# A backbone layer on one core: the scan's values and transposed operands by whole-array transpositions, new state and output in one 64x128 tile product per operand

### What is the reference?

```python
def rwkv7_scan(inputs, s0):
    def step(s, inp):
        r_t, w_t, k_t, v_t, kk_t, a_t = inp
        sa = jnp.einsum('bhvk,bhk->bhv', s, -kk_t)
        s = (s * w_t[:, :, None, :] + sa[..., None] * (kk_t * a_t)[:, :, None, :]
             + v_t[..., None] * k_t[:, :, None, :])
        return s, jnp.einsum('bhvk,bhk->bhv', s, r_t)
    xs = tuple(jnp.moveaxis(z.astype(jnp.float32), 1, 0) for z in inputs)
    s_last, y = lax.scan(step, s0, xs)
    return jnp.moveaxis(y, 0, 1), s_last
...
for d in range(N_DIR):
    s0 = jnp.zeros((b, RWKV_HEADS, RWKV_HEAD_DIM, RWKV_HEAD_DIM), jnp.float32)
    yc, s_ctx = rwkv7_scan(tuple(in_dir(z, d) for z in in_c), s0)
    yl, _ = rwkv7_scan(tuple(in_dir(z, d) for z in in_l), s_ctx)
```

### Which lines change?

- `joint` is gone. Products B of both pairs come first, one pair after the other, then K of both; each has its two heads in the two quadrants of equal halves, with A and Q side by side as the 128 moving columns. L stands alone in the same two quadrants.
- V, tB and tK are made by transpositions of 128x128, four per pair and operand, in place of products with a unit matrix. They read a copy of the operands in which a chunk's parity selects the half of the partitions and the two heads stand side by side.
- Transposed operands and masked products are kept next to each other (tK with Lk, tB with Lb). One product of 64 rows and 128 columns gives the contribution to the new state (upper half of the output) and to the output y (lower half); steps S and Y become one, of 12 products per pair and chunk where there were 20.
- ScalarE no longer multiplies the old state by the decay; VectorE adds the old state to the sum (one addition for each head of a pair) and then multiplies both by the decay in one operation, in place of two fused ones.
- The layout in memory, its stores and its loads change accordingly: loads into the interleaved buffers are in pieces of 256 bytes.

```diff
-                    sp.dma_start(place(i, d)[:, G:OPS], o[:, d, :]).then_inc(s_o, 16)
+                    slots = place(i, d)[:, 0:10 * G].rearrange("p (x d t) -> p x d t", d=2, t=G)[:, 1:5, d, :]
+                    sp.dma_start(slots, o[:, d, 0:O_PEND].rearrange("p (x t) -> p x t", t=G)).then_inc(s_o, 16)
+                    sp.dma_start(place(i, d)[:, 10 * G + 4 * d:10 * G + 4 * d + 4], o[:, d, O_PEND:]).then_inc(s_o, 16)
...
+        sums = [n.ps(f"sums{u}", [P, 2, 512]) for u in U]
+        bank = [[sums[u][:, x, :] for x in range(2)] + [pair[u][:, x, :] for x in range(2)] for u in U]
...
-                src = env["ops"][:, it]
+                by_chunk = lambda v: v.rearrange("p (k t) -> p k t", t=HD)
                 for u in U:
+                    src = env["ops"][u, it]
                     if own:
-                        sp.dma_start(aq[u][:, it % 2, :, :], src[u][:, :, 2 * G:4 * G + 4]).then_inc(s_aq[u][it % 2], 16)
+                        for x in range(2):
+                            sp.dma_start(aq[u][:, it % 2, :, x, :], by_chunk(src[:, (6 + 2 * x) * G:(8 + 2 * x) * G])).then_inc(s_aq[u][it % 2], 16)
+                        sp.dma_start(till_end[u][:, it % 2, :], src[:, 10 * G:OPS]).then_inc(s_aq[u][it % 2], 16)
                     if rest:
-                        sp.dma_start(ob[u][:, :, :], src[u][:, :, 4 * G + 4:OPS]).then_inc(s_ob[u], 16)
-                        sp.dma_start(over[u][0:HD, :, :], src[u][HD:P, :, 0:4 * G]).then_inc(s_over0[u], 16)
-                        sp.dma_start(over[u][HD:P, :, :], src[u][0:HD, :, 0:4 * G]).then_inc(s_over1[u], 16)
+                        sp.dma_start(kb[u][:, :, :].rearrange("p x t -> p (x t)"), src[:, 2 * G:6 * G]).then_inc(s_kb[u], 16)
+                        for r, part in enumerate(HALVES):
+                            for h, head in enumerate(HALVES):
+                                sp.dma_start(xp[u][part, :, h, :], by_chunk(src[head, 0:6 * G])[:, r::2, :]).then_inc(s_xp[u], 16)
...
-            def of_ops(x, b, first):
-                return lambda h, k: (x if b is None else x[:, b])[h, k // 4, first + (k % 4) * HD:first + (k % 4 + 1) * HD]
-
             def of(x):
                 return lambda h, k: blocks(x)[h, k, :]
 
-            unit = lambda h, k: stack[h, :]
-
-            def one(u, to, lhs, rhs, across, k):
-                for h, other in zip(HALVES, HALVES[::-1]):
-                    mm = nc.tensor.matmul(bank[u][to][other if across else h, k * HD:(k + 1) * HD], lhs(h, k), rhs(h, k), start=True, stop=True)
-                return mm
-
-            def two(u, first, second):
+            def decayed(u, a):
+                it, b, half = a
+                pe.wait_ge(s_aq[u][b], half * 48 + 48)
+                pe.wait_ge(s_kb[u], 16 * it + 16)
+                DV[u].wait(pe, "W5", it - 1)
                 for k in range(8):
-                    mm0 = one(u, *first[1:], False, k)
-                    mm1 = one(u, *second[1:], True, k)
-                PE[u].did(first[0], mm0)
-                PE[u].did(second[0], mm1)
-
-            def side_by_side(u, k, lhs, rhs, first, across):
-                d, c = k // 4, k % 4
-                for h, other in zip(HALVES, HALVES[::-1]):
-                    moving = rhs[h, d, first:first + 2 * G].rearrange("p (x t) -> p x t", x=2)[:, :, c * HD:(c + 1) * HD]
-                    to = bank[u][2 + d][other if across else h, 2 * c * HD:2 * (c + 1) * HD].rearrange("p (x f) -> p x f", x=2)
-                    mm = nc.tensor.matmul(to, lhs(h, k), moving, start=True, stop=True)
-                return mm
-
-            def joint(r, a):
-                it, b, half = a
-                uB, uK = (0, 1) if r == 1 else (1, 0)
-                for u in U:
-                    if r == 1:
+                    for h in HALVES:
+                        mm = nc.tensor.matmul(bank[u][2][h, k * HD:(k + 1) * HD], aq[u][h, b, k, 0, :],
+                                              kb[u][h, 2 + k // 4, k % 4 * HD:(k % 4 + 1) * HD], start=True, stop=True)
+                PE[u].did("L", mm)
+
+            def turned(u, name, v, to):
+                for x in range(4):
+                    src = xp[u][:, 4 * v + x, :, :].rearrange("p h t -> p (h t)")
+                    mm = nc.tensor.transpose(bank[u][to][:, x * P:(x + 1) * P], src, env["ident"])
+                PE[u].did(name, mm)
+
+            def side_by_side(u, name, first, a):
+                for k in range(8):
+                    d, c = k // 4, k % 4
+                    for h in HALVES:
+                        moving = aq[u][h, a[1], k, :, :].rearrange("p x t -> p (x t)")
+                        mm = nc.tensor.matmul(bank[u][2 + d][h, c * P:(c + 1) * P], kb[u][h, first + d, c * HD:(c + 1) * HD], moving, start=True, stop=True)
+                PE[u].did(name, mm)
+
+            def begin(r, a):
+                it = a[0]
+                if r == 0:
+                    for u in U:
+                        decayed(u, a)
+                    for u in U:
+                        pe.wait_ge(s_xp[u], 64 * it + 64)
+                        turned(u, "V", 0, 3)
+                elif r == 1:
+                    for u in U:
                         AC[u].wait(pe, "V", it)
-                    else:
-                        DV[u].wait(pe, EVICTED[FIRST_OF[u][0]][1] + "1", it)
-                for k in range(8):
-                    mmB = side_by_side(uB, k, of_ops(ob[uB], None, 0), aq[uB][:, b], 0, False)
-                    mmK = side_by_side(uK, k, of_ops(over[uK], None, G), over[uK], 2 * G, True)
-                PE[uB].did("B", mmB)
-                PE[uK].did("K", mmK)
-
-            def begin(u, r, a):
-                it, b, half = a
-                oA, oB = of_ops(aq[u], b, 0), of_ops(ob[u], None, 0)
-                xV, xK = (of_ops(over[u], None, k * G) for k in range(2))
-                if r == 0:
-                    pe.wait_ge(s_aq[u][b], half * 16 + 16)
-                    pe.wait_ge(s_ob[u], 16 * it + 16)
-                    pe.wait_ge(s_over0[u], 16 * it + 16)
-                    pe.wait_ge(s_over1[u], 16 * it + 16)
-                    DV[u].wait(pe, "W5", it - 1)
-                    two(u, ("L", 2, oA, oB), ("V", 3, xV, unit))
+                        side_by_side(u, "B", 2, a)
+                elif r == 2:
+                    for u in U:
+                        DV[u].wait(pe, "Lb1", it)
+                        side_by_side(u, "K", 0, a)
                 elif r == 3:
-                    DV[u].wait(pe, second_done[u], it)
-                    two(u, ("tB", 2, oB, unit), ("tK", 3, xK, unit))
+                    for u in U:
+                        DV[u].wait(pe, "Lk1", it)
+                        turned(u, "tB", 2, 2)
+                        turned(u, "tK", 1, 3)
...
-                at = (c, 7 - c)
-                every = [(d, h) for d in range(2) for h in HALVES]
-                region = lambda to, k, d, h: bank[u][to][h, (2 * k + d) * HD:(2 * k + d + 1) * HD]
-                blk = lambda x, d, h: blocks(x[u][b])[h, at[d], :]
-                own = lambda x, d, h: aq[u][h, b, d, x * G + at[d] % 4 * HD:x * G + (at[d] % 4 + 1) * HD]
+                at = (c, 3 - c)
+                every = [(d, x) for d in range(2) for x in range(2)]
+                blk = lambda v, d, x: v[u][b][HALVES[x], d, at[d] * HD:(at[d] + 1) * HD]
+                both = lambda v, d, x: v[u][b][HALVES[x], d, at[d], :, :].rearrange("p v t -> p (v t)")
+                sum_of = lambda d, x, part: sums[u][part, x, (2 + d) * HD:(3 + d) * HD]
                 if step == "X":
                     if c:
-                        DVc[u].wait(pe, f"Sb{c - 1}", it)
+                        DVc[u].wait(pe, f"S{c - 1}", it)
+                        ACc[u].wait(pe, f"Y{c - 1}", it)
                     else:
                         DV[u].wait(pe, "W5", it)
-                        DVc[u].wait(pe, "Sb3", it - 1)
-                    for d, h in every:
-                        nc.tensor.matmul(region(0, 0, d, h), blk(La, d, h), blk(V, d, h), start=True, stop=False)
-                        nc.tensor.matmul(region(0, 0, d, h), own(0, d, h), S[u][h, c % 2, d, :], start=False, stop=True)
+                        DVc[u].wait(pe, "S3", it - 1)
+                        ACc[u].wait(pe, "Y3", it - 1)
+                    for d, x in every:
+                        h = HALVES[x]
+                        nc.tensor.matmul(sums[u][h, 0, d * HD:(d + 1) * HD], blk(La, d, x), blk(V, d, x), start=True, stop=False)
+                        nc.tensor.matmul(sums[u][h, 0, d * HD:(d + 1) * HD], aq[u][h, b, 4 * d + at[d], 0, :], S[u][h, c % 2, d, :], start=False, stop=True)
...
-                    for d, h in every:
-                        mm = nc.tensor.matmul(region(1, 0, d, h), blk(Wf, d, h), X[u][h, d, :], start=True, stop=True)
-                elif step == "S":
+                    for d, x in every:
+                        h = HALVES[x]
```

(150 more changed lines are left out.)

1 line of the change is left out of this document (removed).

### Where does the old version spend its time?

How to read it: one execution, slowest core, us unless ns; L and a number is a source line. 1 busy time by engine, 2 the same in 40 slices (tenths; PEclk the granted TensorE clock), 3 DMA queues, 4 the chain that set the end, 5 groups by cost and what they waited for, 6 DMA issues and landing times. The chain is left out here.

```text
span 4078.8 us, 103829 instructions
## 1 busy us (share of the span) xinstructions
PE 3552.7 (87%) x45005; PEld 3118.6 (76%) x45005; DVE 2323.3 (57%) x4187; ACT 1949.0 (48%) x3279; POOL 1228.0 (30%) x1222
## 2 busy tenths in 40 slices
PE   5699999999958878878778688897599999999997
PEld 2578888888757767767677588675599999999986
DVE  3236666640036666666667655343666676766676
ACT  3346666641136656666666544232244444444454
POOL 1223333331045555655554255101011011110102
PEclk7799999999979889999899799898699999999999
DMA  5235555542253343333431576343367676666786
GB/s 173 71 115 179 176 180 170 176 149 75 67 130 83 81 108 97 96 92 88 106 93 46 157 218 189 123 143 123 100 201 214 206 211 207 202 213 202 236 282 224
DMA packets 565227, 611.98 MB, mean 150 GB/s; under 512 B 66018, under 2 KB 469284, under 8 KB 563748
## 3 DMA queue, kind: packets, MB, share of 16 engines
q1 hardware_dynamic: 515620, 493.82, 39.4%
q0 software_dynamic: 22688, 80.75, 6.7%
q10 hardware_dynamic: 26464, 30.77, 2.5%
HBM read 443.62 MB, written 161.50 MB: 148 GB/s over the span
## 5 line engine op out<-in xcount | busy, mean ns | idle before, releaser
L578 PE MATMUL moe_h<-moe_xt_hi,moe_w_hi 128*128 128x256 f32 x2048 | 582.5, 284 | 7.4 <-DVE moe_w_lo L430 3.6
L430 DVE TENSOR_TENSOR moe_w_lo<-moe_w_lo_whole,moe_w_hi 128x2048 fp32r<-128x2048 f32 x254 | 446.4, 1757 | 242.4 <-ACT moe_w_hi L646 195.6
L578 PE MATMUL moe_h<-moe_xt_lo,moe_w_hi 128*128 128x256 f32 x2048 | 580.2, 283 | 0.0
L578 PE MATMUL moe_h<-moe_xt_hi,moe_w_lo 128*128 128x256 f32 x2048 | 580.1, 283 | 0.0
L1963 PE MATMUL inward_pp<-u_u_hi,inward_w_hi 128*128 128x512 f32 (+1 forms) x1360 | 527.6, 388 | 20.7 <-POOL inward_w_lo L2123 20.7
L1963 PE MATMUL inward_pp<-u_u_lo,inward_w_hi 128*128 128x512 f32 (+1 forms) x1360 | 516.2, 380 | 0.0
L1963 PE MATMUL inward_pp<-u_u_hi,inward_w_lo 128*128 128x512 f32 (+1 forms) x1360 | 515.8, 379 | 0.0
L578 PEld LDWEIGHTS moe_h<-moe_xt_hi,moe_w_hi 128*128 128x128 f32 x2048 | 393.3, 192 | 18.4 <-issue 5.8
L578 PEld LDWEIGHTS moe_h<-moe_xt_lo,moe_w_hi 128*128 128x128 f32 x2048 | 393.4, 192 | 3.6
L578 PEld LDWEIGHTS moe_h<-moe_xt_hi,moe_w_lo 128*128 128x128 f32 x2048 | 393.3, 192 | 0.0
L486 POOL DMA_INDIRECT scratch_x<-moe_ys,moe_who x30 | 86.4, 2880 | 869.7 <-DVE moe_ys L752 750.4
(11 more groups left out here) (394 smaller groups left out, 9672.0 us busy)
## 6 DMA issues: line engine op xcount, KB each, us to landing
moe_w_lo_whole<-in_moe_w SPq DMA_DIRECT2D x384, 512.0 KB, 5.2
scratch_ops<-inward_ops SPq DMA_DIRECT2D x72, 514.0 KB, 3.8
scan_over<-scratch_ops SPq DMA_DIRECT2D x72, 512.0 KB, 10.0
inward_w_lo_whole<-in_w_in SPq DMA_DIRECT2D x38, 512.0 KB, 4.6
scan_aq<-scratch_ops SPq DMA_DIRECT2D x36, 516.0 KB, 5.0
scratch_gates<-inward_out SPq DMA_DIRECT2D x64, 256.0 KB, 2.1
all_late<-in_w_mod POOLq DMA_DIRECT2D x32, 512.0 KB, 4.7
rest_modsum<-scratch_gates SPq DMA_DIRECT2D x64, 256.0 KB, 3.6
```

The costliest lines, as they stand in the source:

```text
L430: return nc.vector.tensor_tensor(x_lo, x, x_hi.bitcast(F32), ALU.subtract)
L578: mm = nc.tensor.matmul(hb[ft % 2][m][:, 0:CAP], w_, x_, start=(k == 0 and part == 0), stop=(k == KD - 1 and part == 2))
```

### What were the times without the change?

| | before |
|---|---|
| time, median of 3 runs | 4067.14 us (4065.93 to 4076.84) |
| the profiled execution, its own time | 4080.58 us |
| its span | 4078.8 us |
| granted TensorE clock, mean | 0.939 |
| PE busy | 3552.7 us (87%) |
| DVE busy | 2323.3 us (57%) |
| ACT busy | 1949.0 us (48%) |
| POOL busy | 1228.0 us (30%) |
| the scan's products | from 1132.3 to about 2252 us of the span |
| PE busy from 1600 to 1800 us | 161.7 of 200 us, granted clock 0.93, DMA share 0.36 |

### Did it help?

New time over old: 1.0069, so slower.

The changed kernel takes 4094.72 us (median, 4090.61 to 4107.33) against 4065.93 us: ratio 1.0069, interval 1.0055 to 1.0082. It is 28.8 us slower. The profiled execution of it has a span of 4092.9 us; that of before was itself some 14 us above its median, so the two traces differ by 14 us only.

A forecast was written before the change was run, and what follows sets the result against it. TensorE's order was taken to set the pace of the scan's 18 iterations. 4.0 - 3.1 - 0.6 + 2.5 + 1.0 - 1.0 = 2.8 us an iteration, about 50 us in all, gave 4018 us, range 3960 to 4090.

The forecast's parts named there:

- the price of the state step's products: State and output in the scan: 24 overlapping products take 1.5 us where 40 took 2.5 us, saving 4.0 us an iteration.
- a way to the slower side: State step: if full-width products don't overlap, 24 take about 2.5 us, 3.7 us added stay, about 4090 us; slower had 0.24.
- The load that was said to have time: Loads of the scan: they come in finer pieces but have some 40 us.
- The regrouping of B and K: Joint product stages: side by side in two quadrants, about 3.6 us each in place of 2.0, 3.1 us more an iteration.
- the wait for the masks: TensorE between the joint stages: VectorE masks one pair under the other's products, so the 2.5 us wait an iteration goes.
- 1 us of slow clock: Second joint stage, 3.3 us against 2.0: part of its slowness goes with the mask wait, some 1 us an iteration.
- L and the transpositions: L alone in two quadrants, transpositions of 0.15 us each for unit products: 0.6 us more; tB and tK cost the same.
- Waits: TensorE in the scan: the 2.5 us mask wait goes, perhaps 1 us of the state's saving returns as waits.

### Why was the prediction wrong?

The prediction was 4018 us, a gain of 50 us; the kernel lost 28.8 us.

**The step that failed is the price of the state step's products: 62 ns was put on a full-width product, and nothing on a change of shape.** The prediction said that 24 products in place of 40 would take 1.5 us a chunk instead of 2.5, if products of 64 rows and 128 columns overlap between the row halves as 64x64 ones do: 4.0 us saved an iteration. The step took 3.6 us, against 2.7 us before in the same measure. Over the scan it rose from 197 to 260 us, 3.5 us more an iteration, an error of 7.5 us an iteration. With nothing changed but the 16 wide products of a chunk split into 32 of 64x64, which then use all four quadrants, the step fell to 1.6 us (115 us over the scan) and the kernel to 4062.0 us, ratio to before 0.9992. **The main cause of the outcome is the full-width product, with its changes of shape; taking it back alone removes the whole loss, 32.8 us.**

**They overlap, and are slow all the same.** With the products issued for one row half after the other, a full-width product of one half and one of the other start within 10 ns of each other. But a full-width product costs 0.11 us, where a 64x64 one costs 0.06 us in two quadrants and 0.04 us in four, and each change between the two shapes adds 0.15 us. An estimate from these rates: 16 wide products 1.8 us, 8 narrow ones 0.5 us and eight changes 1.2 us are 3.5 of the 3.6 us. The prediction had no row with such a product, and took the rate of another shape for it. It had named a way to the slower side, with 4090 us, and the measured 4094.7 us lies near that by luck: that case asked for products that don't overlap and a step as long as before. The step came out 0.9 us longer instead, the wait for the late load was in no sum, and idle time fell by more than was forecast.

**How the price of a change was found.** Each group of six products goes from 64x128 to 64x64 and back. Grouping both pairs halved the changes, with the same products, and took 0.59 us from the step (3.63 to 3.04 us), 0.15 us for each change. Taking one row half after the other doubled them and cost 1.8 us (5.4 us), of which eight more changes are 1.2 us, an estimate from that price; the rest is mostly the products with the old state, no longer side by side. The Trainium skill, "TensorEngine Tiling (Array Packing)", section "Key Properties", says that changing the tiling mode, not just the tile, drains TensorE. By that the trace agrees, and gives a size. The Trainium skill, "TensorEngine Tiling (Array Packing)", section "Available Configurations", lists 64x128 as two independent tiles. With that the trace agrees too, by the starts within 10 ns. Without the eight changes the 24 products would take some 2.5 us, an estimate: less than the 2.7 us of before, but more than the 1.6 us of quadrant products. So a wide product bought nothing over its two quadrants; a step of wide products without changes of shape was not run.

**The load that was said to have time had none.** The prediction gave the finer loads "some 40 us". That is true for K, B and the parity copy. A, Q and the decays share a buffer with the state step of the iteration two back, and are issued 5 us before product L needs them, with 5 us from issue to landing. Six transfers in place of two took 5.2 us to issue, and L waited 58.8 us for the last of them. With one contiguous transfer per pair, the wait was 7.8 us and the kernel 4063.3 us, 31.5 us less. Together with the quadrant products it took 4038.1 us, ratio to before 0.9937: both are causes, and either alone is as large as the loss.

**The regrouping of B and K** was said to cost 3.1 us an iteration and to give back 2.5 us of the wait for the masks and 1 us of slow clock. The cost came in part, 44 us in all or 2.4 us an iteration; the wait went. Alone, in the kernel before, the regrouping changed nothing: 4063.9 against 4066.8 us, with B and K 42 us longer and idle time 57 us shorter, of which up to 24 us is the difference between the two profiled executions. The mechanism was right, its balance near zero instead of +0.4 us an iteration.

**L and the transpositions** were put at 0.6 us more; they cost 24 us in all, 1.3 us an iteration. Part of it is clock: eight transpositions of V took 1.97 us behind L's wait (clock 0.62 from 1752 to 1756 us) and 1.09 us in other iterations. With the contiguous load 110 us remained, against 93 before.

**Waits.** Idle time fell by 117 us (244 to 127), far more than the net 1.5 us an iteration forecast (2.5 saved, 1.0 returned). Longer products hide the waits for VectorE and ScalarE, and the reverse holds too: the state step 145 us shorter brought some 103 us of idle time back, and 33 us of gain. The decay update on VectorE is part of this: two operations of 274 ns became two of 283 and one of 698 ns (medians), on the path from one chunk's state to the next. The trace shows what that one is slow beside: 13 of its 144 executions had no GpSimd instruction beside them and took 291 to 294 ns, and all 104 that took over 320 ns had one. What it costs the kernel wasn't tried.

### What carries over to other kernels?

Fewer products are not fewer microseconds: count the time of a product by its shape, by what stands beside it and by the changes of shape between them, and if no row of the trace has that shape, give the assumption a chance of its own. Before a load is called early, find the release of its buffer; the layout that suits the array is paid by the transfer that stands on the path. Where an engine waits a fifth of its time on a chain of others, only part of what is taken from its work reaches the end: here 33 us of 145.

### What did the runs show of the hardware?

- 40 float32 products of 64x64x64 take 1.63 us when spread over four quadrants (41 ns each) and 2.7 us in two (68 ns each, first start to last end). 24 products of which 16 have 128 columns of weights take 3.63 us in the same measure.
- Products of 64x128 in the two row halves overlap: they start within 10 ns of each other. One more of them costs 0.11 us, one more of 64x64 in two quadrants 0.06 us.
- A weight load for 64x128 lasts 186 ns and one for 64x64 135 ns (medians); each change between the shapes costs about 0.15 us beside that (3.63 us with eight, 3.04 us with four).
- A load of 4 KB and one of 516 KB, issued from the same queue, landed 5.2 and 5.0 us after their issue (medians).
- In the order by row half the granted clock from 1100 to 2300 us was 0.82, a mean of stretches at 1.2 and 2.4 GHz, with TensorE busy 1121 of 1200 us; in the changed kernel 0.93 with 1049 of 1200 us busy. A busier array did not get the higher clock.
- VectorE's multiplication of 128x128 values by a broadcast decay, both operands in SBUF, takes 291 to 294 ns with no GpSimd instruction beside it and up to 1352 ns beside one (median of all 698 ns). The additions before it, with one operand in PSUM, stayed at 271 to 286 ns in all 288 cases, 264 of them beside GpSimd too; the two fused operations on 128x64 of the kernel before took 267 to 286 ns each.
